# Splitting the convolution tail and setting it between the steps of the HGRN head normalization, on other scratch buffers

**Profile.** One profiled execution on the slowest core, in us unless ns is written; L12 is line 12 of the kernel. 1 busy time (PEld: TensorE's weight loads), 2 busy tenths in 40 slices (PEclk: granted clock), 3 DMA queues, 4 the chain that ended last, 5 costly groups with the idle time before them and its releaser, 6 DMA issues.

```text
span 9094.7 us, 91195 instructions; the slowest of 8 cores (9029.9 to 9094.7 us)
## 1 busy us (share of the span) xinstructions
PE 4787.1 (53%) x26616; PEld 2406.0 (26%) x26616; DVE 3943.1 (43%) x6362; ACT 2343.7 (26%) x3610; POOL 2965.0 (33%) x4993
## 2 busy tenths in 40 slices
PE   1454555555566665555234445555555555555554
PEld 0222222232222322222112223222222222222222
DVE  1333444444444444444323334444444444444444
ACT  1333222222222222222123332222222222222221
POOL 2333333333333333333233333333333333333333
PEclk9666677777666667777666667777677767777777
DMA  4111110000000011100221110000000000000000
GB/s 120 49 46 44 27 31 32 29 33 29 30 30 29 29 34 39 37 29 27 82 68 50 44 46 12 30 32 31 29 29 30 29 29 31 32 30 30 29 30 27
DMA packets 128908, 335.90 MB, mean 37 GB/s; under 512 B 16866, under 2 KB 52384, under 8 KB 128416
## 3 DMA queue, kind: packets, MB, share of 16 engines
q1 hardware_dynamic: 128416, 330.07, 11.4%
HBM read 254.53 MB, written 75.50 MB: 36 GB/s over the span
## 4 chain that ended last, share of the span: by engine, by line
PE 26%; DVE 23%; POOL 16%; issue 14%; ACT 12%; DMA 7%; DVEq 1%; SPq 1%; POOLq 0%; ACTq 0%
PE ps L388 6%; PE ps L375 6%; PE ps L658 5%; DVE sb_RC L512 5%; DVE sb_Eb L527 3%; ACT sb_xs L414 3%; PE ps L423 3%; DMA sb_xres<-x 2%; DVE sb_tA L732 2%; DMA sb_xres<-x1s 2%; POOL sb_Sbf L629 2%; POOL sb_Sbf L636 2%; DVE sb_xres L774 2%; POOL sb_QK L489 2%; PE ps L554 2%
## 5 line engine op out<-in xcount | busy, mean ns | idle before, releaser
L375 PE MATMUL ps<-sb_hT,sb_Wi 128*128 128x512 bf16 x7680 | 1953.7, 418 | 331.4 <-DVE sb_xres L774 298.8
L423 PE MATMUL ps<-sb_cbf,sb_xs 128*128 128x128 bf16 x2048 | 259.0, 306 | 1758.8 <-ACT sb_xs L414 1758.8
L375 PEld LDWEIGHTS ps<-sb_hT,sb_Wi 128*128 128x128 bf16 x7680 | 799.5, 106 | 1440.5 <-issue 881.8
L388 PE MATMUL ps<-sb_Wi,sb_hT 128*128 128x512 bf16 (+1 forms) x3072 | 773.8, 422 | 42.7 <-ACT sb_hT L430 42.7
L554 PE MATMUL ps<-sb_vtok,sb_kT 64*128 64x128 bf16 x3072 | 238.0, 290 | 902.9 <-ACT sb_kT L543 494.8
L423 PEld LDWEIGHTS ps<-sb_cbf,sb_xs 128*128 128x128 bf16 x2048 | 198.2, 138 | 1821.8 <-issue 1821.8
L414 ACT ACTIVATE sb_xs<-sb_xin,sb_sm 128x1024 bf16<-128x1024 f32 x256 | 294.3, 1150 | 1292.7 <-POOL sb_sm L411 1292.7
L629 POOL TENSOR_SCALAR sb_Sbf<-sb_Gf,sb_CPf 128x128 bf16<-128x128 f32 x896 | 332.5, 371 | 716.5 <-DVE sb_Gf L624 712.4
L639 DVE SCALAR_TENSOR_TENSOR sb_Sb<-sb_Sb,sb_DB,ps 128x128 f32<-128x128 f32 x1024 | 355.5, 347 | 368.4 <-PE ps L554 189.5
L769 PE MATMUL ps<-sb_Wo,sb_yT 128*128 128x512 bf16 (+1 forms) x2080 | 482.4, 393 | 18.3 <-DVE sb_QK L528 15.5
L658 PE MATMUL ps<-sb_ybuf,sb_Wcd 128*128 128x512 bf16 (+1 forms) x2108 | 463.4, 381 | 26.1 <-POOL sb_ybuf L1051 26.1
(11 more groups left out here) (142 smaller groups left out, 8448.2 us busy)
## 6 DMA issues: line engine op xcount, KB each, us to landing
sb_xin<-x SPq DMA_DIRECT2D x128, 512.0 KB, 4.0
sb_xin<-x1s SPq DMA_DIRECT2D x128, 512.0 KB, 4.0
sb_xin<-w_in SPq DMA_DIRECT2D x64, 512.0 KB, 3.9
sb_xres<-x SPq DMA_DIRECT2D x63, 512.0 KB, 4.7
x1s<-sb_xres SPq DMA_DIRECT2D x63, 512.0 KB, 2.9
sb_xres<-x1s SPq DMA_DIRECT2D x63, 512.0 KB, 4.1
y<-sb_xres SPq DMA_DIRECT2D x63, 512.0 KB, 2.9
sb_xin<-w_out SPq DMA_DIRECT2D x16, 512.0 KB, 4.2
```

The source lines that it names most:

```text
L375: i = nc.tensor.matmul(ps[b][:], lhsT=Wi[:, kc, fc * 128:(fc + 1) * 128], rhs=hT[:, kc, :], start=(kc == 0), stop=(kc == 7))
L388: i = nc.tensor.matmul(ps[b][:, 0:ncols], lhsT=hT[:, kc, tg * 128:(tg + 1) * 128], rhs=Wi[:, kc, col0:col0 + ncols], start=(kc == 0), stop ...
L423: i_ = nc.tensor.transpose(out=pbf[:, kc * 128:(kc + 1) * 128], in_=xs[:, kc * 128:(kc + 1) * 128], identity=IDB)
```

**Timings so far.**

| | before |
|---|---|
| time, median of 2 runs | 9093.99 us (9055.62 to 9132.37) |
| profiled execution | 9095.73 us, span of its slowest core (core 1) 9094.7 us |
| PE busy | 4787.1 us, 53% |
| DVE busy | 3943.1 us, 43% |
| POOL busy | 2965.0 us, 33% |
| ACT busy | 2343.7 us, 26% |
| chain that ended last | PE 26%, DVE 23%, POOL 16%, issue 14%, ACT 12%, DMA 7% |
| median span of cores 0 to 3, of cores 4 to 7 | 9088.0 us at clock 0.706, 9038.6 us at clock 0.723 |

**Reference program.**

```python
def conv_branch(a_val, a_glu, a_gate, conv_w, conv_b, ln_g, ln_b, pw):
    y = a_val * jax.nn.sigmoid(a_glu)
    y = lax.conv_general_dilated(
        y, conv_w[:, None, :], window_strides=(1,), padding=[(CONV_PAD, CONV_PAD)],
        dimension_numbers=('NWC', 'WIO', 'NWC'), feature_group_count=CONV_WIDTH) + conv_b
    y = jax.nn.silu(layernorm(y, ln_g, ln_b))
    y = y @ pw
    return y * jax.nn.silu(a_gate)
...
    # hgrn_branch: per head, forward and backward recurrences over chunks of 64
    o = rmsnorm(o_f + o_b, norm_g)
    o = o.reshape(bsz, seq, HGRN_WIDTH).astype(c_gate.dtype)
    return o * jax.nn.silu(c_gate)
...
    # trunk, per layer
    h = rmsnorm(x, norm_g[l])
    p = h @ w_in[l]
    ...
    y = jnp.concatenate([y_a, y_b, y_c], axis=-1)
    x = x + y @ w_out[l]
```

**Patch.**

`conv_tail` is cut into `conv_evac`, `conv_stats`, `conv_norm` and `conv_pw`, which take their scratch tiles from a table. In the main loop they use tiles that are otherwise idle there (`xres`, `kT`, `yT`, `RC`, `Ff`). The convolution's matmuls are emitted inside head 3, behind `nxt(3)` and ahead of head 3's output matmuls; the evacuation stands ahead of the heads' Ln, the statistics behind their Exp, the rest behind the heads' products. The operations and their number stay the same.

```diff
+    def conv_bufs(alt):
+        if not alt:
+            return dict(cn=lambda j: (big[:, j, :], ("big", j)), cnb=lambda j: (osq[:, j, :], ("osq", j)),
+                        csq=lambda j: (osq[:, 2 + j, :], ("osq", 2 + j)), mean=(tA[:, 0, :], ("tA", 0)),
+                        var=(tA[:, 1, :], ("tA", 1)), ex=lambda j: (tA[:, 2, :], ("tA", 2)), rs=(rstd[:], "rstd"))
+        return dict(cn=lambda j: (xres[:, j, 0:T], ("xres", j)), cnb=lambda j: (kT[:, j, :], ("kT", j)),
+                    csq=lambda j: (yT[:, j, 0:T], ("yT", j)), mean=(xres[:, 0, T:2 * T], ("xres", 0)),
+                    var=(xres[:, 1, T:2 * T], ("xres", 1)), ex=lambda j: (RC[:, 0, :], ("RC", 0)),
+                    rs=(Ff[:], "Ff"))
...
+    def conv_evac(l, W, cb, B):
         for j in range(2):
             b = cb[j]
             cbias = sv[:, SV_CB + l * 2 + j:SV_CB + l * 2 + j + 1]
+            for (buf, key), fn in ((B["cn"](j), AF.Identity), (B["cnb"](j), AF.Identity), (B["csq"](j), AF.Square)):
+                S.op("act", lambda: nc.scalar.activation(out=buf[:, 0:W], in_=ps[b][:, 0:W], func=fn, bias=cbias,
+                                                         scale=1.0),
+                     reads=(PS(b), "sv"), writes=(key,))
             ps_free(b)
+
+    def conv_stats(l, W, B):
         bm = ps_alloc()
         bq = ps_alloc()
...
+        S.op("act", lambda: nc.scalar.copy(out=mean[:, 0:W], in_=ps[bm][:, 0:W]), reads=(PS(bm),), writes=(mkey,))
...
+    def conv_norm(l, W, B):
...
+    def conv_pw(l, W, B):
...
@@ -1009,7 +1026,14 @@
         m_head(2, mid=lambda: nxt(1))
         sgu_out(1)
         nxt(2)
-        m_head(3, mid=lambda: nxt(3))
+        cbk = []
+
+        def mid3():
+            nxt(3)
+            cbk.extend(conv_mm(T))
+
+        m_head(3, mid=mid3)
+        CB = conv_bufs(True)
         rbuf = [(tA[:, 0, :], ("tA", 0)), (tA[:, 1, :], ("tA", 1)), (tA[:, 2, :], ("tA", 2)), (rstd[:], "rstd")]
         mb = []
         for h in range(4):
@@ -1017,17 +1041,18 @@
             S.op("pe", lambda: nc.tensor.matmul(ps[b][:], lhsT=ONES128, rhs=osq[:, h, :], start=True, stop=True),
                  reads=("cbf", ("osq", h)), writes=(PS(b),))
             mb.append(b)
+        conv_evac(l, T, cbk, CB)
         for h in range(4):
             rb, rk = rbuf[h]
             S.op("act", lambda: nc.scalar.activation(out=rb, in_=ps[mb[h]][:], func=AF.Ln,
                                                      bias=sv[:, SV_EPS:SV_EPS + 1], scale=1.0),
                  reads=(PS(mb[h]), "sv_c"), writes=(rk,))
             ps_free(mb[h])
-        cbanks = conv_mm(T)
         for h in range(4):
             rb, rk = rbuf[h]
             S.op("act", lambda: nc.scalar.activation(out=rb, in_=rb, func=AF.Exp, scale=-0.5),
                  reads=(rk,), writes=(rk,))
+        conv_stats(l, T, CB)
         for h in range(4):
             rb, rk = rbuf[h]
             S.op("pool", lambda: nc.gpsimd.tensor_tensor(out=big[:, h, :], in0=big[:, h, :], in1=rb, op=ALU.mult),
@@ -1035,7 +1060,8 @@
             S.op("pool", lambda: nc.gpsimd.tensor_tensor(out=yT[:, 4 + h, 16:16 + T], in0=big[:, h, :], in1=gs[:, h, :],
                                                         op=ALU.mult),
                  reads=(("big", h), ("gs", h)), writes=(("yT", 4 + h),))
-        conv_tail(l, T, cbanks)
+        conv_norm(l, T, CB)
+        conv_pw(l, T, CB)
         if i + 1 < NT:
             tile_start(l, i + 1)
         for wg in range(4):
```

More of the change, by code:

```diff
@@ L664, in conv_mm @@
         return cb
-    def conv_tail(l, W, cb=None):
-        if cb is None:
-            cb = conv_mm(W)
+    def conv_bufs(alt):
[8 more added lines that the diff above has]
+    def conv_evac(l, W, cb, B):
         for j in range(2):
@@ L671, in conv_tail @@
             cbias = sv[:, SV_CB + l * 2 + j:SV_CB + l * 2 + j + 1]
[L672 to L677, removed]
@@ L678, in conv_tail @@
-            S.op("act", lambda: nc.scalar.activation(out=csq[:, j, 0:W], in_=ps[b][:, 0:W], func=AF.Square,
-                                                     bias=cbias, scale=1.0),
-                 reads=(PS(b), "sv"), writes=(("osq", 2 + j),))
+            for (buf, key), fn in ((B["cn"](j), AF.Identity), (B["cnb"](j), AF.Identity), (B["csq"](j), AF.Square)):
+                S.op("act", lambda: nc.scalar.activation(out=buf[:, 0:W], in_=ps[b][:, 0:W], func=fn, bias=cbias,
+                                                         scale=1.0),
+                     reads=(PS(b), "sv"), writes=(key,))
@@ L681, in conv_tail @@
             ps_free(b)
+    def conv_stats(l, W, B):
         bm = ps_alloc()
         bq = ps_alloc()
[L685 to L700, removed]
-        ps_free(bm)
-        S.op("dve", lambda: nc.vector.scalar_tensor_tensor(out=tA[:, 1, 0:W], in0=mean, scalar=-1.0, in1=mean,
-                                                          op0=ALU.mult, op1=ALU.mult),
-             reads=(("tA", 0),), writes=(("tA", 1),))
@@ L705, in conv_tail, with fm @@
-        S.op("dve", lambda: nc.vector.tensor_tensor(out=tA[:, 1, 0:W], in0=ps[bq][:, 0:W], in1=tA[:, 1, 0:W], op=ALU.add),
-             reads=(PS(bq), ("tA", 1)), writes=(("tA", 1),))
+        for bank, which in ((bm, "cnb"), (bq, "csq")):
+            def fm():
+                i_ = None
+                for j in range(2):
+                    i_ = nc.tensor.matmul(ps[bank][:, 0:W], lhsT=ONES256, rhs=B[which](j)[0][:, 0:W], start=(j == 0),
+                                          stop=(j == 1))
+                return i_
+            S.op("pe", fm, reads=("cbf", B[which](0)[1], B[which](1)[1]), writes=(PS(bank),))
@@ new lines, in conv_stats @@
+        mean, mkey = B["mean"]
+        var, vkey = B["var"]
+        rs, rkey = B["rs"]
+        S.op("act", lambda: nc.scalar.copy(out=mean[:, 0:W], in_=ps[bm][:, 0:W]), reads=(PS(bm),), writes=(mkey,))
+        ps_free(bm)
+        S.op("dve", lambda: nc.vector.scalar_tensor_tensor(out=var[:, 0:W], in0=mean[:, 0:W], scalar=-1.0,
+                                                          in1=mean[:, 0:W], op0=ALU.mult, op1=ALU.mult),
+             reads=(mkey,), writes=(vkey,))
+        S.op("dve", lambda: nc.vector.tensor_tensor(out=var[:, 0:W], in0=ps[bq][:, 0:W], in1=var[:, 0:W], op=ALU.add),
+             reads=(PS(bq), vkey), writes=(vkey,))
@@ L707, in conv_tail @@
         ps_free(bq)
-        S.op("act", lambda: nc.scalar.activation(out=rstd[:, 0:W], in_=tA[:, 1, 0:W], func=AF.Ln,
+        S.op("act", lambda: nc.scalar.activation(out=rs[:, 0:W], in_=var[:, 0:W], func=AF.Ln,
                                                  bias=sv[:, SV_EPS:SV_EPS + 1], scale=1.0),
-             reads=(("tA", 1), "sv_c"), writes=("rstd",))
-        S.op("act", lambda: nc.scalar.activation(out=rstd[:, 0:W], in_=rstd[:, 0:W], func=AF.Exp, scale=-0.5),
-             reads=("rstd",), writes=("rstd",))
+             reads=(vkey, "sv_c"), writes=(rkey,))
@@ L713, in conv_tail @@
+        S.op("act", lambda: nc.scalar.activation(out=rs[:, 0:W], in_=rs[:, 0:W], func=AF.Exp, scale=-0.5),
+             reads=(rkey,), writes=(rkey,))
+    def conv_norm(l, W, B):
+        mean, mkey = B["mean"]
+        rs, rkey = B["rs"]
         for j in range(2):
@@ L717, in conv_tail @@
             nb_ap = sv[:, SV_NCLB + l * 2 + j:SV_NCLB + l * 2 + j + 1]
[L718 to L736, removed]
+            cn_, ckey = B["cn"](j)
@@ new lines, in conv_norm @@
+            cnb_, bkey = B["cnb"](j)
+            ex, ekey = B["ex"](j)
+            S.op("dve", lambda: nc.vector.tensor_tensor(out=cn_[:, 0:W], in0=cn_[:, 0:W], in1=mean[:, 0:W],
+                                                       op=ALU.subtract),
+                 reads=(ckey, mkey), writes=(ckey,))
+            S.op("dve", lambda: nc.vector.tensor_tensor(out=cn_[:, 0:W], in0=cn_[:, 0:W], in1=rs[:, 0:W], op=ALU.mult),
+                 reads=(ckey, rkey), writes=(ckey,))
+            S.op("act", lambda: nc.scalar.activation(out=ex[:, 0:W], in_=cn_[:, 0:W], func=AF.Exp, bias=nb_ap,
+                                                     scale=ng_ap),
+                 reads=(ckey, "sv_d"), writes=(ekey,))
@@ new lines, in conv_norm @@
+            S.op("pool", lambda: nc.gpsimd.tensor_scalar(out=cn_[:, 0:W], in0=cn_[:, 0:W], scalar1=g_ap, scalar2=b_ap,
+                                                        op0=ALU.mult, op1=ALU.add),
+                 reads=(ckey, "sv", ekey), writes=(ckey,))
+            S.op("dve", lambda: nc.vector.tensor_scalar(out=ex[:, 0:W], in0=ex[:, 0:W], scalar1=1.0, scalar2=None,
+                                                       op0=ALU.add),
+                 reads=(ekey,), writes=(ekey,))
@@ L737, in conv_tail @@
+            S.op("dve", lambda: nc.vector.reciprocal(out=ex[:, 0:W], in_=ex[:, 0:W]), reads=(ekey,), writes=(ekey,))
+            S.op("dve", lambda: nc.vector.tensor_tensor(out=cnb_[:, 0:W], in0=cn_[:, 0:W], in1=ex[:, 0:W], op=ALU.mult),
+                 reads=(ckey, ekey), writes=(bkey,))
```

(15 more changed lines are left out.)

**Predicted.** The prediction took one chain through in-order queues, not an engine, as the bound: whatever delays pointwise matmul L743 delays the tile. A loss of 10.3 us in 30 tiles is 310 us, giving 9,405 us, range 9,300 to 9,480.

**Effect.** Run time went up by 3.8%.

The kernel after takes 9459.43 us (median of 13 runs, 9395.16 to 9532.19); the kernel before took 9105.41 us in the 10 runs beside them. The ratio is 1.0385, with a 95% interval of 1.035 to 1.0421. The profiled execution took 9452.23 us. In some executions the cores of one die run at a lower granted clock and end later than the other die's; in the experiments such runs stand only in medians "of all", and single stretches are compared on core 5 (mean granted clock 0.723 before, 0.715 after) or inside one tile.

A forecast was written before the change was run, and what follows sets the result against it.

The forecast's parts named there:

- the other scratch buffers: At a tile's end, the alternate buffers remove only waits that had ended before the convolution did; no size given.
- The early convolution does not run under head 3's recurrence: On PE, the convolution queues behind transposes awaiting row scaling behind the recurrence, so it starts only 3 us sooner.
- the rest was forecast to become serial: Behind the convolution: head 3's output 3.0 us, evacuations 3.6, table load, Ln and Exp 5.8, then the mean copy.
- the wait was forecast at 2.9 us: On GpSimd, the heads' eight products hold back the convolution's first step by another 2.9 us.
- a tile was forecast to lose 10 to 11 us: The pointwise matmul L743 comes at about 4023 to 4024 instead of 4012.76, 10 to 11 us later.
- The convolution's own time: On PE, 62 convolution matmuls take 13.4 us, ending near 3988 to 3989; they may begin at the low clock.
- it may gain a little: Thirty of 32 tiles have a next tile; the other two may gain a little, no size given.
- The load into the residual buffer: The late load into the residual buffer stays hidden behind the projections; no cost was counted.

**Why the prediction was right.**

The kernel became 3.85% slower (9459.43 us; 9,405 had been forecast, within a range of 9,300 to 9,480), and for the reason that was forecast.

The main cause is the order in which each engine's queue receives the work at the end of a tile, not the other scratch buffers. With the order of before restored and the new buffers kept, the kernel took 9118.0 us, as the kernel before did (9052 to 9125), and the tail of a tile, from the end of the transposes of the next tile's rows to the convolution's pointwise matmuls, 38.5 us against 38.6 before and 50.0 after (medians of one core, core 5; "the traced tile" below is the 14th of the first layer).

- The early convolution does not run under head 3's recurrence. That was right: PE sat idle for 7.3 us in front of the transposes, which wait for a row scaling behind the recurrence on GpSimd, and the convolution is queued behind them. It came 3.2 us sooner on core 5's average, forecast 3. With the matmuls put ahead of the transposes they started some 5 us before the recurrence ended, and the kernel took 9213.13 us, which shows that the queue held them and not the recurrence.
- Behind the convolution the rest was forecast to become serial: head 3's output, then the six evacuations of the convolution, then the table load, four Ln and four Exp of the head normalization, and only then the copy of the convolution's mean. That was right, and it is where most of the overlap was lost. The table load, Ln and Exp on ACT (5.7 us) used to lie under the convolution; now they lie between the evacuations and the mean copy. From the convolution's end to the mean copy 2.3 us became 11.3 in the traced tile. The convolution's place ahead of head 3's output makes up 3.7 of these 9.0 us: with its matmuls alone put back behind that output, the stretch was still 7.7 us on core 5, and the tail 48.3 us, since the convolution then ended 2.1 us later. The rest stayed because the evacuations wait for the convolution and stand ahead of the Ln in ACT's queue, so that the head normalization waits for it too.
- On GpSimd the heads' eight products stand ahead of the convolution's first step. That was right; the wait was forecast at 2.9 us, and the stretch from the mean copy to that step grew by 4.2, from 5.8 to 10.0 us. Most of the 1.3 us beyond the forecast is in the products themselves, which took 11.3 us instead of 10.1: two of them took 1.71 us instead of 1.27, beside DVE's work for the convolution.
- The two queues act together. With the statistics alone moved ahead of the Ln the kernel became slower, 9565.83 us; with the normalization alone ahead of the products it took 9328.07 us; with both ahead of the Ln it took 9175 to 9214 us, and the tail 42.3 us. What is left, 3.6 us a tile over the kernel before, goes with the convolution in front of head 3's output (from its end to the mean copy 6.4 us, against 2.3 before) and the table load that nothing hides (1.28 us), less the convolution's earlier end; no run put the matmuls back as well.
- The size: a tile was forecast to lose 10 to 11 us and lost 11.4 on average (12.4 in the traced one). The convolution's own time was taken as 13.4 us, with the remark that it may begin at the low clock; the row of before says 13.57, and after the change it was at least 15.3 in the traced tile, since it now meets the stretch of low granted clock behind PE's idle time. The stretch from there to the mean copy was added up as 12.4 us and came to 11.3, which offset part of that error by chance: head 3's output, square and copy took 2.1 us, not 3.0.
- One term was wrong. The last tile of each layer has no next rows to transpose, and for it the prediction said, without a reason, that it may gain a little. In the first layer's last tile the time from head 3's score matmuls to the pointwise matmuls rose from 47.3 us (4380.86 to 4428.15) to 51.2 us (4499.50 to 4550.65). The recurrence ended at 4505.78, but the convolution held PE until about 4515: it is longer than what is left of the recurrence, so head 3's output came 15.9 us after the score matmuls instead of 7.7, and the rest lost its overlap as in the other tiles. On core 5 the two last tiles lost 4.1 and 4.3 us; with two tiles in 32 this hardly moved the sum.
- The load into the residual buffer now comes later, and was forecast to cost nothing. The runs bear it out: from the pointwise matmuls to the next tile's transposes core 5 took 180.3 us before and 179.9 after, and DVE's idle time that such loads ended in front of the residual addition was 476 us before and 468 after.

**What to carry to other kernels.**

Before moving a long block on one engine forward, read what stands in front of it and behind it in that engine's queue: here at most 5 of some 15 us of matmuls could be hidden, and what they pushed back had been hiding under them. Look too at what waits for the block on the other engines: evacuations set ahead of other work make that work wait for the block. Follow the moved work's successors into every other queue, since the gain in one (the statistics on ACT) can turn into a longer wait in the next (the products on GpSimd). New scratch buffers help only where the wait that ends last is one for a buffer; here those waits had ended before the convolution did, and with the buffers alone changed the tail moved by 0.2 us.

**What the runs showed of the hardware.**

DVE and GpSimd held each other up. With the heads' products beside the convolution's normalization, DVE's tensor_scalar took 1.40 us instead of 0.43, and a tensor_tensor with both inputs in SBUF 1.74 us instead of 0.69, each ending 0.3 to 0.6 us after a GpSimd product (1.26 us) that had started 0.1 us ahead of it, while a reciprocal took 3.35 us both alone and beside the products. In the kernel after some products took 1.71 us instead of 1.27. The Trainium skill, page "SBUF — State Buffer", section "Who interferes with whom", says that DVE and GpSimd share one pair of ports, that a tensor_scalar in a two-port mode contends with GpSimd, as an instruction with two SBUF inputs does with a GpSimd instruction that reads SBUF, and that the one that issues second waits until the other is done. The trace agrees for both DVE instructions; in which mode the tensor_scalar ran, no row shows.

A change of ACT's function table cost 1.28 us each time, at 4094.09 in the kernel after and at 4051.89 in the one with the convolution's statistics and normalization ahead of the Ln, and at 3977.61 in the kernel before, where the convolution hid it. The Trainium skill, page "ScalarE activation tables: per-element evaluation and per-set limits", section "What a function is on this engine", gives 1283 ns; the trace agrees. Where the Ln stood behind a wait, the load was made only after the wait had ended (2.05 us idle and then 1.28 us, at 4051.89), so it was not had for free in that idle time.

Behind PE's idle time the convolution began at the lower of TensorE's two levels. In the traced tile of the kernel after, PE had been idle for 7.31 us before the transposes; the granted clock was 0.50 (1.2 GHz) from 4071.87 to 4077.08, where the convolution's weight loads came 0.43 us apart, and 1.00 (2.4 GHz) from there to its end, where they came 0.22 us apart. Before, the granted clock was 0.50 from 3973.60 to 3976.46, under the transposes and head 3's output matmuls, and 1.00 when the convolution began, at 3977.37.
